# Sliding attention: probabilities turned by products with diagonal matrices of 1/den instead of scaled and transposed

## The chip, the cores and the metric

The kernel runs on one core of one Trainium2 chip. The metric is the device time of an execution in microseconds (us). The kernel before takes 1338.01 us, the median of 3 runs (1337.99 to 1338.21).

## The reference, cut to what matters

The program is two blocks of a network over 256 tokens of width 1024, in float32. The first block is a state-space mixer, cross-attention and a feed-forward part. The second block has two layers: sliding attention with a feed-forward part, and an RWKV-7 mixer with a feed-forward part. The change touches the sliding attention alone: 16 query heads of 64 columns, 4 key heads, and a sink logit for each head. With 256 tokens and a window of 128 every query block sees both key blocks. For each head:

```
sc = jnp.einsum('bqhgd,bkhd->bhgqk', qb, kbb).astype(F32) * scale
sc = jnp.where(mb, sc, NEG_INF)
m = jnp.maximum(jnp.max(sc, axis=-1, keepdims=True), sink)
p = jnp.exp(sc - m)
p = p / (jnp.sum(p, axis=-1, keepdims=True) + jnp.exp(sink - m))
return jnp.einsum('bhgqk,bkhd->bqhgd', p.astype(vbb.dtype), vbb)
```

## The kernel before, in words

Every engine has its own list of instructions, written out by hand, and waits on semaphores; nothing is reordered between them by a planner. SyncE loads the weights in chunks into a ring of buffers as the products that used them end.

The 16 heads are worked in eight pairs u = 0 to 7. A pair has four tiles of probabilities, each 128 queries by 256 keys: two heads times two token tiles. For a pair:

- TensorE makes the scores (`window_scores`, L1886) in one of two pairs of PSUM banks.
- VectorE applies the mask, takes the row maximum and makes the exponent's bias (`window_max`, L3047 to L3050).
- ScalarE takes the exponential of the four tiles out of PSUM into `w_p` and sums each row into `den` (`window_exp`, L1196), then the exponential of the sink's term (L1199).
- VectorE adds the sink's term to `den` (L3056), takes the reciprocal (L3057) and multiplies each of the four tiles of `w_p` by its own column of `den` (`window_p`, L3060). The last of the four raises `sw_p`.
- TensorE waits for `sw_p` and transposes eight blocks of 128x128 of the pair with the identity (`window_columns`, L1898), into a third pair of banks.
- ScalarE copies them to `w_pT` (L1205).
- After every second pair TensorE multiplies the values by `w_pT` (`window_values`, L1910), ScalarE copies the result (L1211), and TensorE runs pieces of the output projection (`swa_out`, L1922) between the pairs.

The orders that matter. TensorE: the scores of pair u + 2, pieces of the output projection, the turn of pair u, the values. It has the scores of pairs 0 and 1 and a part of the last chunk of the query-key-value product (L1852) ahead of the loop. VectorE: `window_p(u)`, then for u = 0 and 1 the norms and the rotation of the remaining heads (L3007, L3018 to L3031), then `window_max(u + 2)`, and after u = 1 the copies of the turned queries (L3077), whose transposes are L1843 and for which the scores of pair 4 wait. ScalarE: the copy of pair u, the exponentials of pair u + 2, the output of the values.

`w_p` holds four pairs, `w_pT` four pairs. `mm` is the ordinary product, `ident` the 128x128 identity in the constants, `tiled(a, n)` repeats a block n times without copying it, `spread(a, n)` repeats each column n times. L1450 are products of 128x128x128, L2085 transposes in the RWKV-7 mixer, L3243 masked copies there.

Of the kernel before, what the change touches and what calls it, by code (L numbers as in the profile page):

```python
# [9 lines left out]
T = 256  # L10
P = 128
# [475 lines left out]
ALU = mybir.AluOpType  # L487
# [5 lines left out]
def spread(ap, n):  # L493

    return ap.unsqueeze(2).to_broadcast([ap.shape[0], ap.shape[1], n])


def tiled(ap, n):

    return ap.unsqueeze(1).to_broadcast([ap.shape[0], n, ap.shape[1]])  # L500


def build(nc, io):
    ctx = ExitStack()
    with ctx:
# [3 lines left out]
        def sem(name):  # L509
            return ctx.enter_context(nc.semaphore(name))  # L510
# [22 lines left out]
        def carve(start, *sizes):  # L533
            out = []
            for n in sizes:
                assert start + n <= ARENA, (start, n)
                out.append(arena[:, start:start + n])
                start += n
            return out
# [3 lines left out]
        def tiny(n):  # L543
            used_small[0] += n
            assert used_small[0] <= 900
            return small[:, used_small[0] - n:used_small[0]]

        def c_(name, n):
            return cst[:, CS[name]:CS[name] + n]

        def col(name, k=0, n=1):
            return prm[:, COL[name] + k:COL[name] + k + n]
# [4 lines left out]
        ident = c_("ident", P)  # L557
# [89 lines left out]
        sw_p = sem("sw_p")  # L647
# [26 lines left out]
        def b_(n, width=512):  # L674
            return bank[BANK_OF[n]][:, 0:width]

        def pair_(n):

            return bank_pair[BANK_OF[n] // 2].rearrange("p (b n) -> p b n", b=2)
# [13 lines left out]
        def b3(n, a, w):  # L693
# [54 lines left out]
        qkv, w_sq, w_qT, w_kT, w_rope, w_p, w_pT, w_oT = carve(  # L748
            0, 3072, 2560, 2048, 512, 640, 8 * 512, 8 * 512, 2048)
        qkv = qkv.rearrange("p (t d) -> p t d", t=TT)  # L750
        w_sq = w_sq.rearrange("p (t d) -> p t d", t=TT)
        w_qT = w_qT.rearrange("p (k t) -> p k t", k=KB)
        w_kT = w_kT.rearrange("p (k t) -> p k t", k=2)
# [60 lines left out]
        den = tiny(2 * 16)  # L814
# [593 lines left out]
        def _(pe):  # L1408
            mm = nc.tensor.matmul
# [106 lines left out]
            for tt in range(TT):  # L1516
                for kb in range(KB):
                    ins = mm(b_(G["dt"])[:, tt * HEADS:(tt + 1) * HEADS], lhsT=h_mid[:, kb, tt * P:(tt + 1) * P],
                             rhs=wc[:, kb * 512 + 256:][:, :HEADS], start=kb == 0, stop=kb == KB - 1)
# [25 lines left out]
            for tt in range(TT):  # L1545
                n = G["cb"] + tt
                free(n)
                for g in range(GROUPS):
                    ins = mm(b_(n)[:, g * P:(g + 1) * P], lhsT=xc[:, XB + g, tt * P:(tt + 1) * P],
                             rhs=xc[:, XB + GROUPS + g, tt * P:(tt + 1) * P], start=True, stop=True)  # L1550
# [17 lines left out]
            n = G["acs"]  # L1568
# [6 lines left out]
            n = G["s5_y"]  # L1575
            free(n)
            pe.wait_ge(s5_cw, 1)
            for j in range(S5_TILES):
                pe.wait_ge(s5_h, j + 1)
                for r in range(2):  # L1580
                    ins = mm(b_(n)[32 * (j % 4):32 * (j % 4) + 32, (j // 4) * T:][:, :T],
                             lhsT=cw[:, 256 * r + 32 * j:][:, :32], rhs=(Er, Ei)[r][:, j, :],
                             start=r == 0, stop=r == 1, tile_position=(0, 32 * (j % 4)))
# [3 lines left out]
            for q in range(2):  # L1587
                n = G["state"] + q
                free(n)
                for i in range(2):  # L1590
                    g = 2 * q + i
                    ins = mm(b_(n)[:, i * 192:(i + 1) * 192], lhsT=btok[:, g * P:(g + 1) * P],
                             rhs=xdtd[:, g * 192:(g + 1) * 192], start=True, stop=True)
# [24 lines left out]
            n = G["s5_glu"]  # L1618
# [3 lines left out]
            for j in range(2):  # L1622
                for kb in range(2):
                    ins = mm(b_(n)[:, j * T:(j + 1) * T], lhsT=glu[:, kb * S5_W + j * P:][:, :P],
                             rhs=y5g[:, kb * T:(kb + 1) * T], start=kb == 0, stop=kb == 1)
# [5 lines left out]
            for q in range(2):  # L1631
                n = G["off"] + q
                free(n)
                pe.wait_ge(*when_read(G["state"] + q))
                for i in range(2):
                    g = 2 * q + i
                    ins = mm(b_(n)[:, i * 192:(i + 1) * 192], lhsT=xc[:, XB + GROUPS + g, P:2 * P],
                             rhs=prevT[:, g * 192:(g + 1) * 192], start=True, stop=True)
# [43 lines left out]
            for h in range(XA_H):  # L1682
                n = G[f"xa_s{h}"]
# [3 lines left out]
                for tt in range(TT):  # L1687
                    for db in range(2):
                        ins = mm(b_(n)[:, tt * T:(tt + 1) * T], lhsT=qT[:, 2 * h + db, tt * P:(tt + 1) * P],
                                 rhs=kT[:, 2 * h + db, :], start=db == 0, stop=db == 1)  # L1690
# [168 lines left out]
            n, wc = tile_group("qkv", 0, 1), chunk("qkv", 1)  # L1859
            for kb in range(KB):  # L1860
# [4 lines left out]
                ins = mm(b_(n), lhsT=h_mid[:, kb, 0:P], rhs=wc[:, kb * 512:(kb + 1) * 512], start=kb == 0, stop=kb == KB - 1)  # L1865
# [24 lines left out]
            def window_columns(u):  # L1890

                n = G[f"sw_t{u}"]
                pe.wait_ge(sw_p, u + 1)
                free(n)
                for i in range(2):
                    p = w_p[:, ((2 * u + i) % 8) * 512:][:, :512]
                    for j, (m, tt) in enumerate((m, tt) for m in range(TT) for tt in range(TT)):
                        ins = nc.tensor.transpose(pair_(n)[:, i, j * P:(j + 1) * P], p[:, tt * T + m * P:][:, :P], ident)  # L1898
                ins.then_inc(psum_full, 1)

            def window_values(q):
# [57 lines left out]
            for part in range(4):  # L1959
                at, half = whole[part // 2], part % 2  # L1960
                pe.wait_ge(x_mixed, part + 1)
                for i in range(2):
                    out = b_(G["rw_k_a"] + i).rearrange("p (j t) -> p j t", j=2)
                    for j in range(2):
                        for kb in range(4 * half, 4 * half + 4):
                            ins = mm(out[:, j, at], lhsT=wc[:, kb * 512 + 256 * i + j * P:][:, :P], rhs=x_k[:, kb, at],
                                     start=part == 0 and j == 0 and kb == 0, stop=part == 3 and j == 1 and kb == KB - 1,
                                     skip_group_check=True)
# [5 lines left out]
            for i, src in enumerate((x_w, x_a)):  # L1974
                n = G["lora_w"] + i
                free(n)
                pe.wait_ge(x_mixed, 5 + i)
                for kb in range(KB):
                    ins = mm(b_(n, T), lhsT=wc[:, kb * 512 + i * P:][:, :P], rhs=src[:, kb, :], start=kb == 0, stop=kb == KB - 1)
# [18 lines left out]
            n = G["lora_g"]  # L1998
            free(n)
            pe.wait_ge(x_mixed, 7)  # L2000
            for i, m in enumerate((P, 32)):
                for kb in range(KB):
                    ins = mm(b_(n)[0:m, i * T:(i + 1) * T], lhsT=wc[:, kb * 512 + 256 + i * P:][:, :m],
                             rhs=x_g[:, kb, :], start=kb == 0, stop=kb == KB - 1)
# [5 lines left out]
            n = G["kk_ss"]  # L2010
# [3 lines left out]
            for j in range(2):  # L2014
                for q in range(4):
                    fb = 2 * q + j
                    ins = mm(b_(n)[32 * q:32 * q + 32, 0:T], lhsT=c_("headsel", KB * 32)[:, 32 * fb:32 * fb + 32],
                             rhs=kk_sq[:, fb * T:(fb + 1) * T], start=j == 0, stop=j == 1, tile_position=(0, 32 * q))
# [13 lines left out]
            for j in range(2):  # L2032
                for q in range(4):
                    rows_ = slice(32 * q, 32 * q + 32)
                    ins = mm(b_(G["kk_bc"] + q)[:, j * T:(j + 1) * T], lhsT=back[rows_, j * P:(j + 1) * P],
                             rhs=rn_out[rows_, :], start=True, stop=True, tile_position=(32 * q, 0))
# [6 lines left out]
            n = G["bonus"]  # L2043
            free(n)
            pe.wait_ge(rks_ready, 1)
            for j in range(2):
                for q in range(4):
                    fb = 2 * q + j
                    ins = mm(b_(n)[32 * q:32 * q + 32, 0:T], lhsT=bonus_sel[:, 32 * fb:32 * fb + 32],
                             rhs=rks[:, fb * T:(fb + 1) * T], start=j == 0, stop=j == 1, tile_position=(0, 32 * q))  # L2050
# [258 lines left out]
            for j in range(len(STEPS)):  # L2309
# [50 lines left out]
                for h in HALVES:  # L2360
                    n = G[f"tf{j}{h}"]
# [33 lines left out]
        def _(dve):  # L2395
# [12 lines left out]
            tt_ = V.tensor_tensor  # L2408
            ts_ = V.tensor_scalar
# [141 lines left out]
            for i in range(7):  # L2551
                n = G["xbc"] + i
# [4 lines left out]
                for s in (1, 2, 3):  # L2557
                    for j in range(2):
                        fb = 2 * i + j
                        ins = stt(xc[:, fb, s:T], b_(n)[:, j * T:(j + 1) * T - s], col("conv_w", (3 - s) * CONVB + fb),  # L2560
                                  xc[:, fb, s:T], ALU.mult, ALU.add)
# [22 lines left out]
            n = G["dt"]  # L2584
# [15 lines left out]
            for j in range(S5_TILES):  # L2600
                n = s5_group(j)
# [10 lines left out]
                for r in range(2):  # L2612
                    ins = V.tensor_tensor_scan(sgs[j % 2][:, r * T:(r + 1) * T], s_mag[:, j:j + 1].to_broadcast([P, T]),
                                               sgin[:, r * T:(r + 1) * T], 0.0, ALU.mult, ALU.add)
# [10 lines left out]
                if j == 6:  # L2625
                    n = G["acs"]
# [41 lines left out]
            n = G["s5_y"]  # L2668
            dve.wait_ge(psum_full, n + 1)
            for k in range(2):  # L2670
                ins = stt(y5g[:, k * T:(k + 1) * T], uT3[:, k, :], col("s5_d", k), b_(n)[:, k * T:(k + 1) * T],
                          ALU.mult, ALU.add)
# [23 lines left out]
            for tt in range(TT):  # L2696
                for q in range(2):
                    n = G[f"diag{tt}"] + q
                    dve.wait_ge(psum_full, n + 1)
                    part = y_t[:, tt, 384 * q:384 * (q + 1)]  # L2700
# [5 lines left out]
            for q in range(2):  # L2706
                n = G["off"] + q
# [3 lines left out]
                part = y_t[:, 1, 384 * q:384 * (q + 1)]  # L2711
# [44 lines left out]
            for q in range(3):  # L2756
                n = G["tx_ssd"] + q
# [278 lines left out]
            n = G["k_tr"]  # L3036
# [15 lines left out]
            def window_p(u):  # L3052

                at = slice(4 * u, 4 * u + 4)
                dve.wait_ge(sw_exp, u + 1)
                do(tt_(den[:, at], den[:, at], dsk[:, at], ALU.add))  # L3056
                do(V.reciprocal(den[:, at], den[:, at]))  # L3057
                for m in range(4):
                    part = w_p[:, (u % 4) * 1024 + m * T:][:, :T]
                    ins = ts_(part, part, den[:, 4 * u + m:4 * u + m + 1], None, ALU.mult)  # L3060
                ins.then_inc(sw_p, 1)

            for u in range(2):
                window_max(u)
            for u in range(8):
# [7 lines left out]
                if u == 1:  # L3073
                    for q in (2, 3):
                        n = turned_q(q)
# [85 lines left out]
            for q in range(4):  # L3161
                n = G["kk_bc"] + q
                dve.wait_ge(psum_full, n + 1)
                part = r_kk3[:, 2 * q:2 * q + 2, :]
# [173 lines left out]
            n = G["bonus"]  # L3338
            dve.wait_ge(psum_full, n + 1)
            V.tensor_copy(bonus_rows, b_(n, T)).then_inc(bank_sem(n), 1)  # L3340
            for j in range(len(STEPS)):
                for lv in range(LEVELS):
# [24 lines left out]
                    if (j, lv) == (0, 3):  # L3367
                        n = G["tx_bonus"]
# [167 lines left out]
```

## Time and profile before

| | us |
|---|---|
| median of 3 runs | 1338.01 |
| the profiled execution | 1337.57 |
| its span | 1335.4 |
| PE busy | 1299.5 |
| PEld busy | 994.6 |
| DVE busy | 890.3 |
| ACT busy | 352.4 |
| POOL busy | 119.9 |

PE is TensorE's products, PEld its weight loads, which overlap with the products; DVE is VectorE, ACT ScalarE, POOL GpSimd. Times inside the trace count from the start of the span. Products are pipelined and their ends are modelled, so a full PE row does not say that every column was used. The granted clock is a share of full speed: 1.00 is 2.4 GHz, 0.50 is 1.2 GHz.

### The profile page before, as it was taken

To read this page: it belongs to the slowest core of one execution; us is meant where nothing else is said; L and a number is where in the kernel's file an instruction comes from. 1 tells how busy PE (TensorE), PEld (TensorE's weight loads), DVE (VectorE), ACT (ScalarE), POOL (GpSimd) and SP (SyncE) were. 2 spreads that over 40 slices of the span, in tenths; PEclk is the share of its full clock that TensorE was granted. 3 is DMA by queue.
4 is the path that set the end of the run, shared out by engine and by line. 5 is a ranking of instruction groups with operands and counts; after the bars stand their busy time and mean duration, and the time that the engine had idled before them with its cause. 6 is when DMAs were issued, how large, how long until landed. Compare 5 with 4: busy or idle time off the path is not lost.

```text
span 1335.4 us, 25145 instructions
## 1 busy us (share of the span) xinstructions
PE 1299.5 (97%) x10828; PEld 994.6 (74%) x10828; DVE 890.3 (67%) x1504; ACT 352.4 (26%) x756; POOL 119.9 (9%) x184
## 2 busy tenths in 40 slices
PE   7999999999999999899999999998899999999999
PEld 6868648689996444569999457866788776999943
DVE  4588663567787346738989749376665474798973
ACT  2311210312221023612333013612433441233300
POOL 4746000000000011000000000021100000000000
PEclk9989999999999999899999999999999999999999
DMA  8533342345445534044454462510010053445452
GB/s 306 184 126 127 126 147 106 126 151 187 141 179 190 188 126 159 31 158 149 167 190 152 173 241 68 193 55 3 3 35 14 24 190 126 135 182 188 140 185 87
DMA packets 16734, 182.31 MB, mean 137 GB/s; under 512 B 1648, under 2 KB 3952, under 8 KB 6000
## 3 DMA queue, kind: packets, MB, share of 16 engines
q1 hardware_dynamic: 14320, 175.12, 36.0%
q10 hardware_dynamic: 2304, 5.59, 1.1%
q8 instruction: 86, 1.41, 0.4%
q14 instruction: 24, 0.20, 0.0%
HBM read 179.65 MB, written 1.05 MB: 135 GB/s over the span
## 4 chain that ended last, share of the span: by engine, by line
PE 93%; DVE 4%; ACT 1%; issue 1%; DMA 0%; POOL 0%; DVEq 0%; POOLq 0%
PE banks L1763 28%; PE banks L1780 15%; PE banks L1473 11%; PE banks L1440 11%; PE banks L1450 4%; PE banks L2078 3%; PE banks L2067 2%; PE banks L1728 2%; PE banks L1657 2%; PE banks L1426 2%; PE banks L2085 1%; PE banks L2223 1%; PE banks L1922 1%; DVE weight_ring L3243 1%; PE banks L1910 1%
## 5 line engine op out<-in xcount | busy, mean ns | idle before, releaser
L1763 PE MATMUL banks<-xn,arena 128*128 128x128 f32 x1440 | 165.7, 275 | 0.0
L1763 PEld LDWEIGHTS banks<-xn,arena 128*128 128x128 f32 x1440 | 163.2, 192 | 0.0
L1780 PE MATMUL banks<-arena 128*128 128x512 f32 x264 | 121.9, 592 | 0.0
L1763 PE MATMUL banks<-hT,weight_ring 128*128 128x128 f32 x960 | 116.5, 275 | 0.0
L1763 PEld LDWEIGHTS banks<-hT,weight_ring 128*128 128x128 f32 x960 | 111.8, 192 | 0.0
L1473 PE MATMUL banks<-weight_ring,arena 128*128 128x512 f32 x224 | 97.7, 593 | 0.8 <-ACT arena L1364 0.8
L1780 PEld LDWEIGHTS banks<-arena 128*128 128x128 f32 x264 | 49.8, 190 | 60.7 <-issue 60.7
L1780 PE MATMUL banks<-weight_ring,arena 128*128 128x512 f32 x198 | 93.3, 592 | 0.0
L2836 DVE SCALAR_TENSOR_TENSOR arena<-arena,prm 128x255 f32<-128x255 f32 x200 | 87.4, 479 | 5.4 <-ACT arena L1104 3.6
L1473 PEld LDWEIGHTS banks<-weight_ring,arena 128*128 128x128 f32 x224 | 42.2, 190 | 51.3 <-issue 49.7
L1104 ACT ACTIVATE arena<-arena,prm 128x256 f32<-128x256 f32 x100 | 54.7, 593 | 86.3 <-issue 44.2
L1128 ACT ACTIVATE arena<-banks 128x256 f32<-128x256 f32 x90 | 34.6, 384 | 155.7 <-PE banks L1763 155.7
L1440 PE MATMUL banks<-hT,weight_ring 128*128 128x256 f32 x320 | 71.6, 386 | 1.0 <-DVE hT L2426 1.0
L1780 PEld LDWEIGHTS banks<-weight_ring,arena 128*128 128x128 f32 x198 | 37.4, 190 | 45.9 <-issue 45.9
L1440 PE MATMUL banks<-arena,weight_ring 128*128 128x256 f32 x320 | 70.3, 380 | 0.0
L1440 PEld LDWEIGHTS banks<-hT,weight_ring 128*128 128x128 f32 x320 | 61.7, 194 | 10.4 <-issue 1.4
L2887 DVE TENSOR_TENSOR arena<-banks,arena 128x256 f32<-128x256 f32 x90 | 37.9, 421 | 44.2 <-PE banks L1763 42.2
L1440 PEld LDWEIGHTS banks<-arena,weight_ring 128*128 128x128 f32 x320 | 60.4, 190 | 9.2 <-issue 1.2
L3426 POOL TENSOR_SCALAR small<-small 128x1 f32<-128x1 f32 x18 | 7.0, 388 | 664.7 <-ACT xn L921 664.5
L1450 PEld LDWEIGHTS banks<-hT,weight_ring 128*128 128x128 f32 x512 | 58.1, 192 | 1.9 <-issue 1.9
L1763 PE MATMUL banks<-hT,arena 128*128 128x128 f32 x480 | 58.5, 275 | 0.0
L1763 PE MATMUL banks<-xn,weight_ring 128*128 128x128 f32 x480 | 58.5, 275 | 0.0
(455 smaller groups left out, 2153.4 us busy)
## 6 DMA issues: line engine op xcount, KB each, us to landing
weight_ring<-in_wall SPq DMA_DIRECT2D x81, 2048.0 KB, 8.1
weight_ring<-in_wall SPq DMA_DIRECT2D x2, 1024.0 KB, 7.3
x<-in_x_tok ACTq DMA_DIRECT2D x2, 512.0 KB, 4.6
arena<-in_mem_tok SPq DMA_DIRECT2D x1, 1024.0 KB, 17.7
arena<-in_wall SPq DMA_DIRECT2D x1, 1024.0 KB, 5.5
arena<-in_wide SPq DMA_DIRECT2D x2, 512.0 KB, 4.2
out_y<-x ACTq DMA_DIRECT2D x4, 256.0 KB, 2.0
arena<-in_masks ACTq DMA_DIRECT2D x1, 896.0 KB, 9.6
```

What stands on the lines that cost most here:

```text
L1104: ins = A(out[:, j * T:(j + 1) * T], src[:, j * T:(j + 1) * T], ACT.Identity, scale=col(f"fcw{i}", tap * nb_ + fb), bias=col(f"fcb{i}", fb))
L1128: A(out, b_(n, T), ACT.Copy).then_inc(bank_sem(n), 1)
L1426: ins = nc.tensor.transpose(b_(n)[:, j * P:(j + 1) * P], src, ident)
L1440: ins = mm(b_(n)[:, j * T:(j + 1) * T], lhsT=wc[:, kb * 512 + c0:][:, :P], rhs=xT[:, kb, :], start=kb == 0, stop=kb == blocks - 1)
L1450: ins = mm(b_(n)[:, j * T + tt * P:][:, :P], lhsT=wc[:, kb * 512 + c0:][:, :P], rhs=xT[:, kb, tt * P:(tt + 1) * P], start=kb == 0, stop=kb ...
L1473: ins = mm(b_(n, width), lhsT=xT[:, kb, tt * P:(tt + 1) * P], rhs=wc[:, kb * 512 + c0:][:, :width], start=kb == 0, stop=kb == KB - 1)
L1657: ins = mm(b_(n), lhsT=a, rhs=b, start=pair == 0, stop=pair == 3)
L1763: ins = mm(b_(n)[:, j * P:(j + 1) * P], lhsT=weights[:, kb, j * P:(j + 1) * P], rhs=features_[:, kb, :], start=opens and j == 0 and kb == ...
L1780: ins = mm(b_(n), lhsT=a, rhs=b, start=pair == 0, stop=pair == FB // 2 - 1)
L2078: ins = mm(q[SIDE[r ^ swap], r, k], lhsT=stationary(r, swap, k), rhs=moving(r, swap, k), start=True, stop=True, tile_position=(HD * r, HD ...
L2836: ins = stt(out, src, col(f"fcw{i}", tap * nb_ + fb), out, ALU.mult, ALU.add)
L2887: tt_(blocks2(out[i][c % 2])[:, :, at], blocks2(b_(n, T)), blocks2(part), ALU.add).then_inc(bank_sem(n), 1)
```

## The change

A buffer `w_diag` is carved out of the working memory, with room for two pairs, each four blocks of 128x128. `window_p` keeps the sum and the reciprocal, and makes, in one operation, four diagonal matrices: the identity repeated four times, times the four columns of `den`, each spread over 128 columns. The probabilities in `w_p` stay unscaled. `window_columns` turns each block by an ordinary product with the diagonal matrix of its tile as the streaming operand, which transposes it and scales it. The waits and their order stay as they are.

```
+        w_diag = carve(25088, 2 * 4 * P)[0].rearrange("p (b m n) -> p b m n", b=2, m=4)

                     for j, (m, tt) in enumerate((m, tt) for m in range(TT) for tt in range(TT)):
-                        ins = nc.tensor.transpose(pair_(n)[:, i, j * P:(j + 1) * P], p[:, tt * T + m * P:][:, :P], ident)
+                        ins = mm(pair_(n)[:, i, j * P:(j + 1) * P], lhsT=p[:, tt * T + m * P:][:, :P],
+                                 rhs=w_diag[:, u % 2, 2 * i + tt, :], start=True, stop=True)

                 do(V.reciprocal(den[:, at], den[:, at]))
-                for m in range(4):
-                    part = w_p[:, (u % 4) * 1024 + m * T:][:, :T]
-                    ins = ts_(part, part, den[:, 4 * u + m:4 * u + m + 1], None, ALU.mult)
-                ins.then_inc(sw_p, 1)
+                tt_(w_diag[:, u % 2, :, :], tiled(ident, 4), spread(den[:, at], P), ALU.mult).then_inc(sw_p, 1)
```

## Rows read from the trace of the kernel before

**Rows 1.** The page: its head, the engines, the chain's shares by engine.
```profile
span 1335.4 us, 25145 instructions
...
PE 1299.5 (97%) x10828; PEld 994.6 (74%) x10828; DVE 890.3 (67%) x1504; ACT 352.4 (26%) x756; POOL 119.9 (9%) x184
...
PE 93%; DVE 4%; ACT 1%; issue 1%; DMA 0%; POOL 0%; DVEq 0%; POOLq 0%
```

**Rows 2.** Chain of waits in order of time, 500 to 600: start us, us, what.
```profile
534.17 1.14 DVE arena L3060 x4
535.32 0.61 DVE arena L3018
...
544.36 2.69 PE banks L1910 x16
...
552.12 1.02 PE banks L1898 x8
553.14 1.93 PE banks L1910 x16
...
560.62 0.87 PE banks L1898 x8
...
590.64 3.57 PE banks L1450 x32
```

**Rows 3.** Timeline, 535 to 557: start us, us, engine, line, operation, count [idle before <-releaser].
```profile
535.37 1.76 PE L1898 MATMUL banks<-cst,arena 128*128 128x128 f32 x8 [1.49 <-DVE arena L3060]
...
537.36 1.89 PE L1843 MATMUL banks<-cst,arena 128*128 128x128 f32 x8 [0.22 <-DVE arena L3031]
...
540.38 1.14 PE L1886 MATMUL banks<-arena 64*128 64x256 f32 x8 [1.12 <-DVE arena L3077]
...
542.40 1.95 PE L1898 MATMUL banks<-cst,arena 128*128 128x128 f32 x8 [0.89 <-DVE arena L3060]
...
544.94 1.14 DVE L3060 TENSOR_SCALAR arena<-arena,small 128x256 f32<-128x256 f32 x4
...
548.05 1.09 PE L1898 MATMUL banks<-cst,arena 128*128 128x128 f32 x8
...
552.04 0.86 PEld L1898 LDWEIGHTS banks<-cst,arena 128*128 128x128 f32 x8 [0.76 <-DVE arena L3060]
...
556.06 0.86 PEld L1898 LDWEIGHTS banks<-cst,arena 128*128 128x128 f32 x8 [0.33 <-DVE arena L3060]
```

**Rows 4.** Busy by microsecond; the third last number is TensorE's granted clock.
```profile
535.00:536.00 1.00, 0.63 (x4) 0.63 (x5) 0.96 (x4) 0.92 (x5) 0.00 (x0) 0.82 0.95 410
...
539.00:540.00 1.00, 0.25 (x2) 0.00 (x0) 0.93 (x4) 0.40 (x2) 0.00 (x0) 0.98 0.00 0
...
542.00:543.00 1.00, 0.59 (x3) 0.60 (x4) 0.97 (x4) 0.00 (x0) 0.00 (x0) 0.73 0.00 0
543.00:544.00 1.00, 1.00 (x7) 0.95 (x5) 1.00 (x1) 0.00 (x0) 0.00 (x0) 0.50 0.00 0
...
545.00:546.00 1.00, 1.00 (x8) 0.52 (x7) 1.00 (x4) 1.00 (x4) 0.00 (x0) 0.56 0.00 0
...
941.00:942.00 1.00, 0.00 (x0) 0.00 (x0) 1.00 (x2) 0.51 (x1) 0.57 (x2) 1.00 0.00 0
```

**Rows 5.** Lines L3018 and L3047: engine, operation, count, ns min/median/max, starts, forms.
```profile
L3018 DVE TENSOR_TENSOR arena<-arena,small x4: 684/826/959, 502.0 to 535.2; 128x768 f32<-128x768 f32 x2, 128x512 f32<-128x512 f32 x2
...
L3047 DVE TENSOR_TENSOR banks<-banks,arena x8: 689/693/700, 523.8 to 556.2; 128x512 f32<-128x512 f32 x8
```

**Rows 6.** Weight loads of L1898 and of L1450 (585 to 600), same columns.
```profile
L1898 PEld LDWEIGHTS banks<-cst,arena x64: 137/141/231, 530.7 to 565.8; 128*128 128x128 f32 x64
...
L1450 PEld LDWEIGHTS banks<-hT,weight_ring x79: 190/192/192, 590.0 to 600.0; 128*128 128x128 f32 x79
```

**Rows 7.** Timeline, 939 to 945, of the RWKV-7 mixer.
```profile
942.71 0.66 PE L2085 MATMUL banks<-cst,weight_ring 128*128 128x128 f32 x4 [1.83 <-DVE arena L3243]
...
943.88 1.16 PE L2078 MATMUL banks<-weight_ring 64*64 64x64 f32 x64 [0.52 <-DVE arena L3243]
```

## The prediction

> **What bounds the kernel now.** I read the page first: TensorE is busy 97% of the span and makes 93% of the chain that ended last [rows 1]. The reader should see that a microsecond counts only if TensorE itself starts or runs earlier. The edit lies in one stage, the sliding attention, from about 518 to 576 us, so the next view is the chain of waits there [rows 2]. Up to about 530 it is TensorE. From about 531 to 542.4 it is almost all VectorE, with the four scalings (L3060) of pair 1 at 534.17 in it, and those of pair 2 as its last piece ahead of 542.40, and from 542.40 it is TensorE to the end of the stage but for one copy by ScalarE. So scalings of two pairs of eight stand on the path. The timeline says the same from TensorE's side [rows 3]: it idles 1.49 us ahead of the turn of pair 1 and 0.89 ahead of pair 2, both times until L3060; the weight loads of pair 4 are held by it at 552.04. Last, the granted clock by microsecond [rows 4]: it falls to 0.50, the lower level of 1.2 GHz, near 535.6 and again near 542.5, each time after TensorE had idled more than it worked, and stays there until about 539 and 545.9.
>
> **VectorE: what is removed and added.** Four scalings of 128x256 take 1.14 us from the first start to the last end [rows 3]. In their place comes one product of two tiles, 128x512, one operand repeated over four blocks, the other spread over 128 columns. The trace of before has no such operation with both; the nearest are L3018 at 0.68 (one operand spread) and L3047 at 0.693 (a mask repeated over two, but in PSUM) [rows 5]. Bounds: 0.61, the piece that L3018 occupies in the chain [rows 2], and 0.96, the longest L3018, which has 768 elements [rows 5]. I take 0.69, as both neighbours of equal size give it: the turn of each pair is released 1.14 - 0.69 = 0.45 us earlier (0.18 to 0.53).
>
> Pair by pair:
> - Pairs 1 and 2: VectorE works without a gap between them. After pair 1 it goes on at once with L3018 [rows 2], the rope and the next maximum. So pair 2 is released by 2 x 0.45 = 0.90 us earlier, at 541.45. What could be late instead is the scores of pair 4, which TensorE does ahead of this turn: they start at 540.38 when L3077 has read the turned queries [rows 3], and L3077 too comes 0.45 earlier, so they end near 541.05, before 541.45. The turn of the queries (L1843, at 537.36 [rows 3]) starts 0.45 earlier too and keeps its place before L3077, even at 1.89 us. ScalarE's exponentials of pair 2 were ready long before. **0.90 us.**
> - Pair 4: its turn takes 1.02 in the chain instead of the 0.87 of pair 6 [rows 2], since its weight loads came only at 552.04 (0.76 us idle) [rows 3]. **0.15 us.**
> - Pairs 0, 3, 5, 6, 7: nothing. Pair 3's scalings start at 544.94 and end at 546.08, its turn at 548.05 is behind TensorE's own work; at 5 (and alike at 6) the release comes as TensorE gets there [rows 3]; pair 0's falls where TensorE's own work is the bound, and pair 7's stands behind the values and the output pieces. VectorE's 8 x 0.45 = 3.6 us mostly become idle time.
>
> No wait is added. A diagonal buffer is written again two pairs later; by then VectorE has waited for the exponentials of that pair, which stand on ScalarE behind the copy of the earlier pair's turned columns. The probabilities are no longer rewritten, and no DMA moves.
>
> **TensorE: 64 products for 64 transposes.** The same tile is the stationary operand, 128 columns stream. A transposition has 0.109 us in the chain (0.87/8), a full product of 128x128 0.112 (3.57/32) [rows 2, 6]: 0.003 x 8 = 0.02 a pair. The weight load is 0.192 instead of 0.141 [rows 6]; where a turn starts with an empty array that shows once, 0.05. Six pairs (2 to 7) are on the path: up to 6 x 0.07 = 0.42, I take **0.3 lost** (0 to 0.42). The bound on the bad side is that the load is not covered at all: 0.192 a product, 48 x 0.083 = 4.0.
>
> Here the Trainium skill speaks against the change: "Ensure logical transpose operations use transpose, as opposed to a standard matmul" (Trace Analysis, section Transposes), as a transpose skips the arithmetic. The rows of L1450 and L1898 [rows 2] put that advantage at 0.003 us each, and the page has no price.
>
> **The clock.** Pair 2's turn and the first values after it run at the lower level, 1.95 and 2.69 us [rows 3, 2], against 1.02 and 1.93 of their likes at 2.4 GHz [rows 2]. That is 0.93 + 0.76 = 1.69 us on the path. The earlier stretch, 535.6 to 539, hits the turns of pair 1 and of the queries, and VectorE hides it. With the change the idle time ahead of pair 2's turn shrinks: scores end near 541.05, the turn starts at 541.5, so TensorE idles 0.4 instead of 0.89, and it works most of the microsecond (541.5 to 542.5) after which the clock fell. Around 941 to 942.7 it idles 1.83 us, and the clock stays at 1.00 [rows 4, 7]. I take it that the second fall doesn't come: **1.69 us won** (bounds 0 and 1.69; a further loss is a rival).
>
> The skill says that the full clock does not engage for transposes, which do not count as busy in the same way (TensorE: Matmul & The Clock Gate, Part 4: PE-mode transpose). Here it rose to 0.98 at about 539 with only transposes behind it since 535.37 [rows 3, 4], so this case speaks against it; by that rule products would hold the clock up all the more, and the sum would be the one below.
>
> **The sum.** 0.90 + 0.15 + 1.69 - 0.3 = 2.44 us. The profiled execution took 1337.57, of which 1335.4 is the span; so 1335.1, and as the median of the three runs is 0.44 above it, 1335.6.
>
> **The rivals.**
> - *The clock falls as before, or another part of this stage gets the low stretch.* For: the idle times ahead of pair 1 remain. Against: TensorE has more work before the point of the fall. Then 0.90 + 0.15 - 0.3 = 0.75 us: 1337.3.
> - *The clock is won here and lost later.* Everything behind moves by 2.4 us, and with it the moments at which the falls are decided. At 941 to 943.9 TensorE waits for VectorE's L3243 and idles 1.83 and 0.52 us around 0.66 of work [rows 7]; there the clock held. A low stretch there costs about what this one does, 1.7: net 2.44 - 1.7 = 0.7, again 1337.3.
> - *The release does not decide.* If what ends last is another wait, ScalarE's copy or the scores, all that is left is the dearer product: 0 to +0.3, 1338.1. Against it: the idle times name L3060 [rows 3].
> - *Slower: the weight loads show.* The mechanism is the load of the probabilities, 0.192 us a tile, in eight-product groups at 542 to 566. As long as it overlaps with the product before it, a product has 0.112; if it doesn't, 0.192, and 4.0 us are lost against 0.9 to 2.6 won. It turns the sign from 0.112 + 1.05/48 = 0.134 us a product on without the clock's part. At 4.0 without the clock's part: 1338.0 + 4.0 - 1.05 = 1341.0. Against it: 32 products in 3.57 us with the same loads [rows 2, 6].
> - *Slower, by little:* no gain from the clock here and one more fall later, 1.7 - 0.75: 1339.0.
>
> **Chances.** Forecast 0.42 (its own range 1335.0 to 1336.4), clock as before 0.24, won and lost 0.17, release not deciding 0.06, loads showing 0.04, little slower 0.07. The range that holds eight in ten, 1335.0 to 1338.2, takes in the first four but for their edges. A difference of 0.2%, 2.7 us, is about what a measurement of this kernel can tell from no change. Only the lower edge of the forecast (a cheap product, a 0.61 us diagonal) reaches it: faster 0.14; the same 0.81; slower 0.05, which is the showing loads and a piece of the last case.
>
> **What would show it.** Right: one L3059-like group of 8 VectorE products, 128x512, near 0.69 each; VectorE busy 890.3 less 3.6; the turn of pair 2 starting 0.9 earlier, near 541.5; the granted clock 1.00 from 542 to 546 and the first values at 1.9; products 0.11 apart with loads of 0.19. Wrong: the diagonal above 0.96, products 0.19 apart, TensorE's idle time ahead of the turns naming ScalarE, or a new stretch at 0.50 anywhere behind 546.

## The result: 2.4 us slower, and the profile after

| | us |
|---|---|
| before, median of 20 executions in the same comparison | 1337.53 (1335.75 to 1339.05) |
| changed, median of 20 | 1339.96 (1336.23 to 1341.72) |
| ratio | 1.0017, 95% interval 1.001 to 1.0024 |
| profiled execution, changed | 1338.57, its span 1336.4 |

The forecast was 1335.6, its range ended at 1338.2. The spans of the two profiled executions differ by 1.0 only. That is chance ahead of the stage: the first turn of queries begins at 518.46 us before and at 516.48 after, though nothing ahead of it was changed, and in the traces of the experiments it lies at 516.4 to 517.0 or at 518.4 to 518.6, whatever the edit. So I compare the stage itself, from that turn to the first output product behind ScalarE's last copy: 572.36 - 518.46 = 53.90 us before, 573.28 - 516.48 = 56.80 after, 2.90 more. What follows it has the same length, 763.04 and 763.12. (The expectations below round 53.90 to 53.91.)

The page of the changed kernel: the engines.
```profile
PE 1301.6 (97%) x10892; PEld 998.8 (75%) x10892; DVE 885.7 (66%) x1480; ACT 352.2 (26%) x756; POOL 121.7 (9%) x184
```
VectorE lost 24 instructions, as planned (32 scalings for 8 products). TensorE has 64 more records than in [rows 1], though 64 transposes were exchanged for 64 products.

The chain of waits of the changed kernel (start, us, what) beside [rows 2]:
```profile
532.21 0.69 DVE arena L3060
...
538.79 0.70 DVE arena L3060
...
539.53 2.05 PE banks L1899 x16
541.59 1.93 PE banks L1912 x16
...
549.54 1.78 PE banks L1899 x16
```
The reader should see x16 where [rows 2] have x8, and 1.78 to 2.05 us where they have 0.87 to 1.02. The diagonals cost 0.69 and 0.70, as forecast, and the first values 1.93 instead of 2.69.

The line of the products: engine, operation, count, ns min/median/max.
```profile
L1899 PEld LDWEIGHTS banks<-arena x128: 186/192/192, 528.8 to 566.8; 128*128 128x128 f32 x128
L1899 PE MATMUL banks<-arena x128: 272/275/377, 528.8 to 566.9; 128*128 128x128 f32 x128
```
The source issues 64 products; the trace holds 128 loads and 128 products. So each float32 product leaves two records, each with a load of its own, and each transposition one. I call what stands behind a record a pass.

The clock, by microsecond (the third last number), beside [rows 4]:
```profile
536.00:537.00 1.00, 0.03 (x1) 0.00 (x0) 0.93 (x3) 0.07 (x1) 0.00 (x0) 1.00 0.00 0
...
542.00:543.00 1.00, 1.00 (x12) 0.81 (x10) 0.73 (x2) 1.00 (x4) 0.00 (x0) 1.00 0.00 0
```
TensorE idles nearly all of 536 to 538, and the clock stays at 1.00, as from 520 to 560 throughout. 17 of 20 executions of the changed kernel have a mean clock of 0.997; of 21 executions of before, run beside the first four experiments, 17 have 0.995. So the gain on the clock is the rule and not this one trace's luck.

The account of the stage. The turns of pairs 2 to 7 in the chain: 1.95 + 1.02 + 1.02 + 1.02 + 0.87 + 0.88 = 6.76 us before, 2.05 + 1.98 + 1.78 + 1.98 + 1.78 + 1.78 = 11.35 after, 4.59 more. Pair 2's turn starts 23.05 us into the stage instead of 23.94, 0.89 won. The first values: 2.69 - 1.93 = 0.76 won. 4.59 - 0.89 - 0.76 = 2.94, against 2.90 measured.

### The profile page after: what moved, and what is told of

Read it like the earlier page. It is cut to its first block, busy times and chain, and to the rows that moved or that the text cites. A ratio compares the mean times of both kernels' runs of the same rounds, so it can differ in the third digit from the quotient of the medians.

```text
span 1336.4 us, 25249 instructions
## 1 busy us (share of the span) xinstructions
PE 1301.6 (97%) x10892; PEld 998.8 (75%) x10892; DVE 885.7 (66%) x1480; ACT 352.2 (26%) x756; POOL 121.7 (9%) x184
## 4 chain that ended last, share of the span: by engine, by line
PE 89%; DVE 5%; POOL 3%; ACT 1%; issue 1%; DMA 0%; DVEq 0%; POOLq 0%
PE banks L1764 28%; PE banks L1781 15%; PE banks L1474 11%; PE banks L1441 7%; PE banks L1451 4%; PE banks L2080 3%; PE banks L2069 2%; PE banks L1658 2%; PE banks L1729 2%; PE banks L1427 1%; PE banks L2087 1%; PE banks L2225 1%; PE banks L1924 1%; DVE weight_ring L3242 1%; PE banks L1899 1%
```

## The experiments

The theory: a pass is what costs; a float32 product has two, a transposition one; VectorE's half and the clock do what was forecast. The rivals: the product as such, its heavier load or its arithmetic; the new VectorE operation; and, for the clock, that it falls whatever TensorE does. All stages are counted as above.

**Products with the identity, scalings kept.**
```
-  ins = nc.tensor.transpose(pair_(n)[:, i, j * P:(j + 1) * P], p[:, tt * T + m * P:][:, :P], ident)
+  ins = mm(pair_(n)[:, i, j * P:(j + 1) * P], lhsT=p[:, tt * T + m * P:][:, :P], rhs=ident, start=True, stop=True)
```


> The four scalings stay, the 64 transposes become products with the identity. Stage length is from the first L1843 turn to the output product after the last copy: 53.91 us before, 56.80 in the changed kernel. Theory (a full float32 product is two passes, two records, where a transpose is one): 128 records 0.11 apart, each turn 1.8 to 2.0 us, stage 53.91 + 5 x 0.95 - 0.15 and the clock's 0.7 back for the values if TensorE stays busy enough: 57.8, at the old clock pattern 59. Median about +4 us, more than the changed kernel. Rival (what costs is reading the diagonal or VectorE's new operation, not the product as such): stage within 0.3 of 53.91.

Measured: stage 577.74 - 518.44 = 59.30, 5.40 more than before, a little above what the theory gave; median 1344.54 (4 executions) against 1337.37, ratio 1.0048 (1.0031 to 1.0065). The medians are 7.17 apart and not 4 as expected: in the trace 1.92 more came behind the stage, with a low stretch of the clock at 948 (the table further down). In the timeline:
```profile
537.35 1.09 PE L1843 MATMUL banks<-cst,arena 128*128 128x128 f32 x8
...
542.39 3.56 PE L1898 MATMUL banks<-cst,arena 128*128 128x128 f32 x16 [0.89 <-DVE arena L3061]
...
548.96 2.05 PE L1898 MATMUL banks<-cst,arena 128*128 128x128 f32 x16
```
x16 again, 2.05 us, without any diagonal: the product costs, not what VectorE makes. The queries' turn at 537.35 took 1.09 instead of 1.89, so the first low stretch of [rows 4] was gone; the second was not: without the release TensorE still idled 0.89 us ahead of pair 2's turn, which ran low (3.56).

**Diagonals made, transposes kept.** The change with its product taken back to the transposition by `ident`.

> VectorE makes the diagonals as in the changed kernel, but TensorE transposes with the identity as before; the probabilities are left unscaled, so this leaves the division out. Theory (the VectorE half alone wins 2 x 0.45 and 0.15 at pair 4): pair 2's turn starts 0.9 earlier, stage 53.91 - 1.05 = 52.9 if the clock still falls at pair 2, 51.2 if it does not. Rival (the release does not decide): stage 53.9.

Measured: stage 569.91 - 516.52 = 53.39, 0.51 less; ratio 0.9993 (0.9983 to 1.0004), not to be told from no change. The release came, but the clock fell near 537 and stayed low until 543.8, 6.8 us in one piece where the trace of before has two stretches of 3.4:
```profile
538.00 2.08 PE L1887 MATMUL banks<-arena 64*128 64x256 f32 x8 [1.93 <-DVE arena L3075]
540.01 1.97 PE L1899 MATMUL banks<-cst,arena 128*128 128x128 f32 x8
```
The scores of pair 4 ran at the low level too, 2.08 instead of 1.13, and pair 2's turn had to wait for them: it starts 23.49 us into the stage, so only 0.45 of the 0.89 was won. The expectation (52.9, or 51.2) missed this middle.

**One pass: probabilities and diagonals rounded to bfloat16.**
```
+  w_p = w_p.bitcast(mybir.dt.bfloat16)[:, 0:8 * 512]
-  w_diag = carve(25088, 2 * 4 * P)[0].rearrange(...)
+  w_diag = carve(25088, 2 * 4 * P)[0].bitcast(mybir.dt.bfloat16)[:, 0:2 * 4 * P].rearrange(...)
```


> The changed kernel with the probabilities and the diagonals in bfloat16: the same 64 products, each in one pass. Theory (the passes cost, not the product): 64 records instead of 128, a turn of at most 1.0 us instead of 1.8 to 2.0, stage between 50.9 and 53.0, that is the forecast's gain. Rival (an ordinary product instead of a transpose is dear in itself): turns stay near 1.9 and the stage near 56.8.

Measured: stage 568.82 - 516.80 = 52.02; median 1334.39 (6 executions), ratio 0.9977 (0.9963 to 0.9991). The products' line:
```profile
L1900 PEld LDWEIGHTS banks<-arena x64: 95/98/152, 529.1 to 562.4; 128*128 128x128 bf16 x64
L1900 PE MATMUL banks<-arena x64: 219/219/314, 529.1 to 562.4; 128*128 128x128 bf16 x64
```
64 products, 64 records. The same edit that loses with two passes wins with one, although the clock was low from 537.6 to 544.4 here too. By itself it does not single out the pass, since bfloat16 also halves the load (98 ns instead of 192) and shortens the turn of eight to 0.6 us; the next experiment does. The execution in the trace, 1336.04, is one of the slower of the six and lost behind the stage what it had won in it (765.08 against 763.04); that the median is 3.0 us below before rests on the others. This kernel is not the same computation to the last digit, which is why it is an answer on the cause and only perhaps an offer.

**Every transposition twice.** Before with `for _ in range(2):` around the transposition.

> The kernel before with each of the 64 transposes issued twice into the same place: 128 records, as the products have, but no arithmetic, with the identity and the scalings kept. Theory (a pass is what costs, whichever kind): turns of 1.9 to 2.0 us and a stage of 59.0 to 59.5, like the identity products' 59.30. Rival (the arithmetic or the heavier weight load of a product costs more than a transposing pass): clearly below 59, down to 56.5.

Measured: stage 575.80 - 516.81 = 58.99; median 1343.99, ratio 1.0047 (1.0032 to 1.0062). There are three executions, and the one in the trace is 3.3 us shorter than the other two; what those lost more is not known.
```profile
547.31 1.97 PE L1899 MATMUL banks<-cst,arena 128*128 128x128 f32 x16
```
Twice as many transposes, with loads of 141 ns, make the stage as long as the identity products with their 192 ns but for 0.3 us. The rival that the product is dear for its arithmetic or its load is left with that: behind the scores, 1.97 against 2.05 a turn. The clock went as with the identity products: no fall at pair 1's turn, one ahead of pair 2's (3.62 us).

**Filler in two idle places.** To see the clock alone, before with products of the identity with itself, into the bank that the turn overwrites: six ahead of pair 1's wait, four ahead of pair 2's.
```
+  free(n)
+  if u in (1, 2):
+      for j in range(6 if u == 1 else 4):
+          mm(pair_(n)[:, 0, 0:P], lhsT=ident, rhs=ident, start=True, stop=True)
   pe.wait_ge(sw_p, u + 1)
-  free(n)
```


> The kernel before with products of the identity with itself put into TensorE's idle time ahead of the wait for pair 1 (six) and pair 2 (four), overwritten afterwards. Theory (the low stretch at pair 2 follows from TensorE's idle time and costs 1.69 us): the granted clock stays at 1.00 from 530 to 546, pair 2's turn takes 1.1 and the values 2.0, stage 52.2 to 52.5. Rival (the clock falls whatever TensorE does there, or its fall costs nothing at the end): stage 53.9 or more.

Measured: stage 572.05 - 516.97 = 55.08, 1.18 longer; ratio 0.9999 (0.9987 to 1.0011). A miss: the first fall was gone, and another came at 538.
```profile
535.87 1.09 PE L1843 MATMUL banks<-cst,arena 128*128 128x128 f32 x8 [0.89 <-DVE arena L3034]
538.89 2.08 PE L1886 MATMUL banks<-arena 64*128 64x256 f32 x8 [1.93 <-DVE arena L3080]
540.89 2.07 PE L1896 MATMUL banks<-cst 128*128 128x128 f32 x8
```
At 2.4 GHz the queries' turn takes 1.09 instead of the 1.89 of [rows 3], and TensorE then idles 1.93 us for L3080 (the old L3077). The low stretch that followed doubled the scores and the filler itself.

**Filler in the long idle time.** Six ahead of pair 1's turn, seven behind the queries' turn, three ahead of pair 2's.

> The kernel before, with filler products of the identity with itself in three idle places of TensorE: six ahead of pair 1's turn, seven behind the turn of the queries (ahead of pair 4's scores, where the first filler kernel idled 1.93 us before its clock fell) and three ahead of pair 2's turn. Theory (the low stretch comes from these idle times and costs 1.69): the granted clock stays 1.00 from 520 to 560, stage 52.2 (before: 53.91, always to the first output product after the last copy), most executions with a mean clock of 0.997 instead of 0.995, median -1.7 us. Rival (the clock falls whatever is put there): stage 53.9 or more, mean clock 0.995.

Measured: stage 570.88 - 518.58 = 52.30, as the theory had it. But the median is 1336.32 against 1336.43, ratio 0.9993 (0.9984 to 1.0002), where 1.7 us less had been expected, and the mean clock is 0.997 in one execution of eleven and not in most. The interval does not tell no change from the stage's 1.6 us (0.9988); the trace says more.
```profile
542.53 1.09 PE L1904 MATMUL banks<-cst,arena 128*128 128x128 f32 x8
...
941.23 0.66 PE L2093 MATMUL banks<-cst,weight_ring 128*128 128x128 f32 x4 [1.82 <-DVE arena L3251]
942.40 1.99 PE L2086 MATMUL banks<-weight_ring 64*64 64x64 f32 x64 [0.52 <-DVE arena L3251]
944.32 1.85 PE L2075 MATMUL banks<-arena 64*128 64x256 f32 x8
```
The two pieces at 942.40 and 944.32 have 1.16 and 1.13 in the trace of before ([rows 7] for the first). In this trace the 1.6 us won in the stage were lost there: counted from the stage's end, TensorE begins L2075 (the old L2067) at 947.58 no less than 1.54 us later than in the trace of before. At the span's end 0.98 of it is left, 764.02 instead of 763.04.

**Products for pairs 0 and 1 only**, the rest scaled and transposed; seven and three fillers.
```
+  if u in (0, 1): ins = mm(turned, lhsT=block, rhs=w_diag[:, u % 2, 2 * i + tt, :], start=True, stop=True)
+  else:           ins = nc.tensor.transpose(turned, block, ident)
```


> Exact float32: diagonal products for pairs 0 and 1 only, whose second pass falls into TensorE's idle time; the other six pairs are scaled and transposed as before; seven filler products ahead of pair 4's scores and three ahead of pair 2's turn. Theory (a product costs only where TensorE is the bound, the release pays only at pairs 1 and 2): 0.45 won at pair 1, clock held 1.69, nothing lost: stage 51.8, median -2.1 us. Rival (a turn by products costs wherever it stands): 0.95 more for pair 1: stage 52.7.

Measured: stage 570.38 - 518.52 = 51.86; median 1336.42 against 1336.43, ratio 0.9994 (0.9983 to 1.0004). Two passes cost nothing where TensorE waits anyway, and the 0.45 us of VectorE's release are there (52.30 - 51.86 = 0.44). The median, expected 2.1 us below before, did not move, and the trace again has a low stretch at 942:
```profile
943.00:944.00 1.00, 1.00 (x37) 0.88 (x32) 0.00 (x0) 0.66 (x2) 0.00 (x0) 0.50 0.06 16
```

**bfloat16 with filler**, four and seven.

> The one-pass kernel (probabilities and diagonals in bfloat16) with four filler products ahead of pair 1's turn and seven ahead of pair 4's scores. Theory: what that kernel lacked against its sum was the clock, 538 to 544 at the low level; without it the stage is 50.0 to 50.5 instead of 52.0, the median 4 us below before. Rival (ScalarE's copies bind by now, which made one wait of 0.74 in the one-pass kernel): stage 51.5 to 52.

Measured: stage 568.14 - 518.41 = 49.73, a little less than the theory gave; median 1331.07 (5 executions) against 1336.43, ratio 0.9956 (0.9943 to 0.9969), the fastest of all. No fall at 942 in its trace; ScalarE's wait (0.66 us) stayed but did not bind as the rival had it.

**A late filler**, seven products ahead of the second turn of the fifth level in the RWKV-7 mixer, added to three of these kernels.
```
   free(n)
+  if (j, lv, h) == (0, 5, HALVES[1]):
+      for _ in range(7):
+          mm(b_(n)[:, 0:P], lhsT=ident, rhs=ident, start=True, stop=True)
   pe.wait_ge(*when_read(G[f"tl{j}{lv - 1}{h}"]))
```


> The kernel with products for pairs 0 and 1 and its fillers, plus seven filler products ahead of the second turn of the fifth level in the RWKV-7 mixer (line L2085), where TensorE idles 1.83 us and where the clock fell in both earlier filler kernels (942 to 946). Theory (the clock won in the attention was lost there, about 1 us, because everything had moved by 2 us): no low stretch between 560 and 1330, mean clock 0.997 or better in most executions, from the stage's end to the span's end 763.0 instead of 764.1, median 1.5 to 2.5 us below before. Rival (a low stretch turns up somewhere else, or the products there are delayed by the filler): mean clock 0.996 and no change.

> The first filler kernel (all transposes and scalings as before) with the same seven late filler products. Theory: stage 52.3, no later loss, median 1.2 to 2.0 us below before, 0.45 above the kernel with products for pairs 0 and 1. Rival: as there, no change.

> The bfloat16 kernel with fillers, plus the late filler. There the clock did not fall late, so theory: no further gain, stage 49.7, median 5.0 to 5.5 us below before. Rival (each idle time filled is worth something): 6 us or more below.

Measured: ratios 0.9993 (0.9985 to 1.0002), 1.0001 (0.9992 to 1.001) and 0.9976 (0.9968 to 0.9985). All three missed: the medians are 0.65, 0.26 and 3.07 us below before, where 1.5 to 2.5, 1.2 to 2.0 and 5.0 to 5.5 were expected. The timeline of the first says why:
```profile
940.65 2.14 PE L2117 MATMUL banks<-cst 128*128 128x128 f32 x14 [1.83 <-DVE arena L3262]
942.58 1.06 PE L2098 MATMUL banks<-cst,weight_ring 128*128 128x128 f32 x4
```
The filler starts behind the idle time, not in it: the bank that it writes is released by the same VectorE copies. It only put the turn off by its own length, and the clock fell all the same. So the experiment didn't test what it was made for.

All traces together, one for each kernel, say what is known of the late stretch (us):

| kernel | stage | from its end to the span's end | low stretch at 936 to 952 |
|---|---|---|---|
| before | 53.90 | 763.04 | no |
| changed | 56.80 | 763.12 | no |
| identity products | 59.30 | 764.96 | yes |
| diagonals unused | 53.39 | 762.59 | no |
| bfloat16 | 52.02 | 765.08 | yes |
| transposes twice | 58.99 | 762.70 | no |
| filler in two places | 55.08 | 763.45 | yes |
| filler in the long idle time | 52.30 | 764.02 | yes |
| products for pairs 0 and 1 | 51.86 | 764.12 | yes |
| bfloat16 with filler | 49.73 | 762.06 | no |
| the last three, with the late filler | 52.32, 51.87, 49.72 | 765.18, 765.99, 765.45 | yes |

Without the late filler, the late stretch goes with 0.4 to 2 us more behind the stage than in the trace of before. But it is not the price of a shorter stage: the identity products have it with a stage 5.4 us longer, and bfloat16 with filler, the shortest, has not. Nor is the idle time enough: before, the unused diagonals and bfloat16 with filler idle the same 1.83 us there, and the clock held. What decides it stays open. An exact float32 version faster than before was not found.

## Why the prediction was wrong, point by point

- **Which work bounds the stage:** right. Pairs 1 and 2 were on VectorE's path, all other turns on TensorE's.
- **VectorE's term:** right. 0.69 us a diagonal (L3060, x8), 0.89 won at pair 2 against 0.90.
- **TensorE's term: the step that failed.** It read "a full product of 128x128 0.112 (3.57/32)" and set it beside "a transposition" of 0.109. The 32 records are 16 products. The right pair is 0.223 (3.57/16) and 0.109, and the six turns that it counted cost 11.35 - 5.83 = 5.52 more, with pair 2's old turn taken at 1.02; with the 0.15 of pair 4, which the forecast counted by itself, 5.67. It was put at 0.3, with 0.42 as its end; even the bound on the bad side, 4.0, was too low. For an exchange of record for record the 0.3 was right, as the identity products and the doubled transposes show (59.30 - 58.99); what was missing is that the records double. The trace of before could have told it, in lines whose products the source counts: in [rows 3] L1886 has 8 records for 4 products, and the last chunk of the query-key-value product is one loop over eight blocks (L1852, `KB` = 8), and its source view of before has
```profile
L1852 PEld LDWEIGHTS banks<-weight_ring,hT x16: 186/190/190, 520.5 to 528.7; 128*128 128x128 f32 x16
L1852 PE MATMUL banks<-weight_ring,hT x16: 592/593/697, 520.5 to 529.2; 128*128 128x512 f32 x16
```
and L1898 of [rows 6] has 64 loads for 64 transposes.
- **The clock:** right in place and size here, and partly by luck. The low stretch at pair 2 went, 0.93 + 0.76 us, and TensorE idled 0.44 ahead of that turn, as forecast. But four traces show that the release alone does not hold the clock. Before has two falls. With the second passes alone (identity products) the first one is gone and the one at pair 2 stays. With the release alone (unused diagonals) the clock falls near 537, behind the idle time of 1.93 us, and pair 2's turn runs low. The changed kernel has both, and of the four it alone holds the clock, behind the same 1.93 us. With turns as cheap as the forecast took them (bfloat16, no filler) it fell too. So in the changed kernel the 1.69 us came together with the second passes that the forecast left out; without them it takes filler products. That the passes act by keeping TensorE busier is argued, not shown, and each pattern rests on one trace and on the mean clocks of its executions.
- **The rule against the change,** in the Trainium skill (Perfetto Trace Analysis, section Transposes): I set it aside on 0.003 us. The runs agree with it, at 0.11 us a product. A transposition is not the cheaper record (0.109 against 0.111, and transposing twice costs nearly the same as the product); it is one record instead of two.
- **The sum with the term mended:** 5.67 - 0.90 - 0.15 - 1.69 = 2.93 us slower, against 2.90 in the stage and 2.43 between the medians.
- **The rivals:** the one of the showing loads had the right sign and the wrong mechanism. No load shows; records stand 0.11 apart with loads of 0.192, there are only twice as many. Its point where the sign turns is off as well: counted from the transposition's 0.109 it is 0.131 a product and not 0.134. "Slower, by little", 1339.0, is nearest to the measured 1339.96, but by chance: neither the lost gain nor the later fall happened. The one that loses the clock later did not happen to the changed kernel in its trace. "The release does not decide" is refuted by pair 2's turn starting 0.89 earlier and by the 0.44 us of the kernel with products for pairs 0 and 1.
- **The range** ended at 1338.2: the unknown was bounded by the loads' 0.192, but given 0.04, since one misread row seemed to exclude it.

## What to carry to other kernels

Before you price an operation by a row of the trace, count the records of one line whose calls the source counts; xN counts passes, and every float32 product counted here has two where a transposition has one. Folding a scaling into a turn by a diagonal matrix shortens the stage where TensorE waits anyway, or where the operands may be bfloat16; on a path that TensorE sets, it trades 0.45 us of VectorE for 0.9 us of TensorE. Terms of a forecast can hang together: here the gain on the clock came with the very passes that cost more. And a stage made shorter is not a kernel made shorter: look at the granted clock behind it too.

## What the runs showed of the hardware that was not expected

- Idle time can be moved but still be paid: at the higher clock TensorE reached its next wait sooner, idled 1.93 instead of 1.12 us and lost the clock there (filler in two idle places). The identity products and the changed kernel idle 1.92 and 1.93 us at the same place and hold it there; ahead of it they work 3.1 us on end.
- Code that had not been touched, some 370 us behind the edit, can get a low stretch and lose 0.4 to 2 us by it. Eight of the thirteen traces have one between 936 and 952, six of them of the seven filler kernels; the traces of before and of the changed kernel have none. What decides it is open.
- A bfloat16 product of 128x128 here has a load of 98 ns and a record of 219 ns, and eight of them take 0.6 us at 2.4 GHz; the float32 ones have 192 and 275 for each of their two passes.
